# Unread TensorE products in the first waits, and transposing DMAs for the second prompt group of a diffusion-transformer layer

### Which function is being tuned?

```python
def _layer(x, mod, p, ctx_ckv=None, ctx_kr=None, rope=None):
    shift_a, scale_a, gate_a, shift_f, scale_f, gate_f = mod      # SiLU(cond) @ w_mod + b_mod
    h = _rms(x, p['g_attn_pre']) * (1.0 + scale_a) + shift_a
    proj = h @ p['w_in']                                          # cq 256 | ckv 128 | kr 32 | u 512 | v 512
    ...
    q = (_rms(cq, p['g_q']) @ p['w_uq'])                          # 8 heads x (64 + 32)
    ckv = _rms(ckv, p['g_kv'])
    ...
    attn = _attend(q, k, val)
    sgu = _sgu(u, v, p['w_sgu'], p['b_sgu'], p['g_sgu'], p['beta_sgu'])
    mix = jnp.concatenate([attn, sgu], axis=-1) @ p['w_o']
    x = x + gate_a * _rms(mix, p['g_attn_post'])
    h = _rms(x, p['g_ffn_pre']) * (1.0 + scale_f) + shift_f
    f = jnp.square(jax.nn.relu(h @ p['w_ff1'])) @ p['w_ff2']
    x = x + gate_f * _rms(f, p['g_ffn_post'])
    return x, ckv, kr
```

### Which lines change?

Three places. (1) A helper `warm` issues products of 512 columns that nobody reads: 24 after the second modulation product, 21 after the third, 6 ahead of the first latents and 14 behind them. (2) The eight units `h.P1.*` (TensorE, ScalarE, VectorE) go. In their place SyncE issues four transposing DMAs straight from the normalised rows into `HT`, each of 128 rows x 1024 channels. (3) Eight units `ht.P1.*` scale and shift `HT` in place, all on VectorE, at other places of the list; the first waits for the last of the four DMAs.

```diff
-    "h.P1.0 pv.P0.0.0 h.P1.1 or.S.0 den.P0.0 h.P1.2 fin.S.0 h.P1.3 s.P0.2.0 h.P1.4 o.S.1.1 s.P0.3.0 h.P1.5 or.S.1 pv.P0.1.0 sgu.P0.0 den.P0.1 o.S.2.0",
-    "pv.P0.2.0 den.P0.2 s.P0.4.0 h.P1.6 o.S.2.1 pv.P0.3.0 h.P1.7 fin.S.1 s.P0.5.0 den.P0.3 o.S.3.0 aT.P0.0 lat.P1.0 fin.S.2 aT.P0.1 or.S.2 pv.P0.4.0",
+    "pv.P0.0.0 or.S.0 den.P0.0 fin.S.0 s.P0.2.0 ht.P1.0 o.S.1.1 ht.P1.1 s.P0.3.0 ht.P1.2 or.S.1 ht.P1.3 pv.P0.1.0 ht.P1.4 sgu.P0.0 den.P0.1 o.S.2.0 ht.P1.5",
+    "pv.P0.2.0 den.P0.2 s.P0.4.0 ht.P1.6 o.S.2.1 ht.P1.7 pv.P0.3.0 fin.S.1 s.P0.5.0 den.P0.3 o.S.3.0 aT.P0.0 lat.P1.0 fin.S.2 aT.P0.1 or.S.2 pv.P0.4.0",
...
+        def warm(b, key, n):
+
+            claim(b, key)
+            for k in range(n):
+                pe.matmul(b.ap[:, 0:512], ident_bf[:, :], XNB["S"][:, k % 4, 0:512], start=True, stop=True)
+
         first_modulation(0)
         first_h()
-        for j in (2, 1, 3):
-            first_modulation(j)
+        first_modulation(2)
+        warm(Q[7], "warm2", 24)
+        first_modulation(1)
+        warm(Q[7], "warm1", 21)
+        first_modulation(3)
...
         def latent(g, t):
-            if t == 0:
+            if t == 0 and g == "P1":
+                pe.wait_ge(*h_dve.at((g, 7)))
+            if t == 0 and g != "P1":
                 for kc in range(8):
...
+        warm(Q[4], "warmh", 6)
         first_latents()
+        warm(S[0], "warml", 14)
...
+        def scaled_h(g, kc):
+            if kc == 0:
+                dve.wait_ge(*hT_in.at((g, 3)))
+            dve.tensor_scalar(out=HT[g][:, kc, :], in0=HT[g][:, kc, :], scalar1=modA[:, 0, kc, 0:1], scalar2=modB[:, 0, kc, 0:1], op0=ALU.mult, op1=ALU.add).then_inc(
+                h_dve.mark((g, kc)))
...
+        def turned_h(g):
+            p = full_before(g)
+            for i in range(4):
+                if i == 0:
+                    sp.wait_ge(*bank("u.%s.3" % p).full.at(("u", p, 3)))
+                    sp.wait_ge(*bank("v.%s.3" % p).full.at(("v", p, 3)))
+                    sp.wait_ge(*lat_bank(p, 3).full.at(("lat", p, 3)))
+                sp.wait_ge(*xnb_dve.at((g, i)))
+                sp.dma_start_transpose(out=HT[g][:, :, i * 128:(i + 1) * 128], in_=XNB[g][:, i, :]).then_inc(hT_in.mark((g, i), 16), 16)
...
         for j in (10, 11):
             sp.wait_ge(*lat_bank("O", 3).full.at(("lat", "O", 3)))
             gate_spread_dma(j)
+        turned_h("P1")
         latents_out("P1")
```

More of the change, by code:

```diff
@@ L327, in build_program @@
     hid_dve = sig("hid_dve")
+    hT_in = sig("hT_in")
+    h_dve = sig("h_dve")
     turned_in = sig("turned_in")
@@ L565, in normal_h @@
                     assert ("u", "S", 3) in issued and ("lat", "S", 3) in issued
-                if g == "P1":
-                    assert ("u", "P0", 3) in issued and ("lat", "P0", 3) in issued
             claim(b, ("h", g, kc))
@@ L668, in gate_v @@
             if g != "S":
-                pe.wait_ge(*h_bank(g, 7).out_dve.at(("h", g, 7)))
+                pe.wait_ge(*(h_dve.at((g, 7)) if g == "P1" else h_bank(g, 7).out_dve.at(("h", g, 7))))
             for kc in range(8):
@@ L1502, in dve_program @@
         first_lat()
-        do_units({"xn": x_norm, "ctx": context, "m": modulation, "h": normal_h, "lat": latent, "ms": mean_squares, "ln": lat_norm, "lT": turn_latents, "cT": turn_queries,
+        do_units({"xn": x_norm, "ctx": context, "m": modulation, "h": normal_h, "ht": scaled_h, "lat": latent, "ms": mean_squares, "ln": lat_norm, "lT": turn_latents, "cT": turn_queries,
                   "kr": spread_keys, "q": query, "qr": rotated_cos, "qs": rotated_sin, "rq": rotated, "K": keys, "V": values, "vs": value_stats, "vn": value_norm, "sgu": sgu,
```

### What does the profiler show before the change?

The page is one execution under the profiler, slowest core; times in us unless marked ns, Lnnn a source line. Parts: engine busy times, 40 slices in busy tenths (PEclk is TensorE's granted clock), DMA queues, the critical chain, the costliest instruction groups (busy, mean ns, idle before and its releaser), DMA issues.

```text
span 650.4 us, 13104 instructions; the slowest of 8 cores (640.6 to 650.4 us)
## 1 busy us (share of the span) xinstructions
PE 575.1 (88%) x4175; PEld 352.1 (54%) x4175; DVE 322.5 (50%) x731; ACT 288.4 (44%) x620; POOL 38.3 (6%) x83
## 2 busy tenths in 40 slices
PE   2355798888796998979999999999999999999996
PEld 1332454555243543445566666676666666666762
DVE  4617756567366798664532533253353335325332
ACT  3436979764457447653442332252233234224231
POOL 8100100000101001020100000000000000000000
PEclk9857998797797999978999999999999999999999
DMA  8999962678694043979999020013012001101001
GB/s 184 168 165 233 172 170 57 98 110 146 119 198 164 1 87 130 159 122 163 172 171 182 27 78 1 0 66 34 2 55 44 1 1 70 30 1 66 2 1 66
DMA packets 23058, 60.42 MB, mean 93 GB/s; under 512 B 11589, under 2 KB 12857, under 8 KB 18898
## 3 DMA queue, kind: packets, MB, share of 16 engines
q0 software_dynamic: 9072, 48.32, 39.7%
q1 hardware_dynamic: 13922, 11.26, 6.5%
HBM read 86.25 MB, written 6.96 MB: 143 GB/s over the span
## 4 chain that ended last, share of the span: by engine, by line
PE 70%; DMA 10%; issue 6%; DVE 6%; ACT 5%; POOL 2%; DVEq 0%; ACTq 0%; POOLq 0%
PE ps L804 25%; PE ps L818 21%; DMA w_lat_bf<-w_lat 5%; PE ps L775 5%; PE ps L831 4%; DMA xfP<-xp 4%; PE ps L722 2%; PE ps L582 2%; DMA wmB<-w_mod 2%; PE ps L671 1%; PE ps L679 1%; ACT PT L983 1%; PE ps L538 1%; PE ps L746 1%; PE ps L508 1%
## 5 line engine op out<-in xcount | busy, mean ns | idle before, releaser
L804 PE MATMUL ps<-h2T,w 128*128 128x256 bf16 x1536 | 197.6, 275 | 3.6 <-DVE h2T L1493 2.2
L804 PEld LDWEIGHTS ps<-h2T,w 128*128 128x128 bf16 x1536 | 150.0, 98 | 59.6 <-issue 6.3
L818 PE MATMUL ps<-w,hid 128*128 128x512 bf16 x640 | 160.4, 380 | 0.0
L1048 ACT ACTIVATE rl<-ps 128x256 f32<-128x256 f32 x192 | 73.3, 383 | 194.0 <-PE ps L804 189.0
L1513 DVE TENSOR_TENSOR hid<-rl 128x256 bf16<-128x256 f32 x166 | 69.8, 424 | 140.5 <-ACT rl L1048 139.5
L818 PEld LDWEIGHTS ps<-w,hid 128*128 128x128 bf16 x640 | 62.2, 98 | 47.8 <-issue 0.6
L983 ACT ACTIVATE PT<-ps 128x1024 bf16<-128x1024 f32 x56 | 56.1, 1020 | 18.6 <-PE ps L722 9.8
L775 PE MATMUL ps<-w_o_bf,catT 128*128 128x512 bf16 x192 | 49.1, 403 | 0.9 <-issue 0.5
L1056 ACT ACTIVATE junk<-ps 128x512 bf16<-128x512 f32 x24 | 14.4, 601 | 37.3 <-PE ps L818 23.9
L775 PEld LDWEIGHTS ps<-w_o_bf,catT 128*128 128x128 bf16 x192 | 19.1, 102 | 21.9 <-issue 6.1
L1468 DVE TENSOR_TENSOR otmp<-ps,G_a 128x512 f32<-128x512 f32 x24 | 16.6, 690 | 27.7 <-ACT junk L992 27.6
(11 more groups left out here) (285 smaller groups left out, 686.5 us busy)
## 6 DMA issues: line engine op xcount, KB each, us to landing
w<-w_ff POOLq DMA_DIRECT2D x16, 1024.0 KB, 20.1
wmB<-w_mod POOLq DMA_DIRECT2D x8, 1024.0 KB, 10.7
wmA<-w_mod POOLq DMA_DIRECT2D x4, 1024.0 KB, 19.6
xfP<-xp POOLq DMA_DIRECT2D x8, 512.0 KB, 19.0
xfS<-xs POOLq DMA_DIRECT2D x4, 512.0 KB, 7.4
xfO<-xs POOLq DMA_DIRECT2D x4, 512.0 KB, 40.7
w_o_bf<-w_o POOLq DMA_DIRECT2D x1, 2048.0 KB, 17.1
x<-xs POOLq DMA_DIRECT2D x4, 512.0 KB, 7.3
```

The lines of the kernel that those rows point to most:

```text
L804: mm = pe.matmul(b.ap[:, 0:256], w1[fc // 4][:, kc, (fc % 4) * 128:(fc % 4 + 1) * 128], h2T[sg % 2][:, kc, :], start=kc == 0, stop=kc == 7)
L818: mm = pe.matmul(b.ap, hid[r][:, i * 128:(i + 1) * 128], w2[fc // 4][:, fc % 4, half * 512:(half + 1) * 512], start=fc == 0, stop=fc == 31)
L1048: act.activation(out=rl[fc % 2][:, :], in_=b.ap[:, 0:256], func=AF.Relu).then_inc(b.out_act.mark(("f1", sg, fc)))
```

### How long did it take before?

| | before |
|---|---|
| time, median of 3 | 653.05 us |
| profiled execution, its own time | 651.41 us |
| its span on the slowest core (core 2) | 650.4 us |
| spans of the 8 cores | 640.6 to 650.4 us |
| TensorE matmul busy | 575.1 us, 88% |
| VectorE busy | 322.5 us, 50% |
| ScalarE busy | 288.4 us, 44% |

### What was predicted before the run?

Weight waits bound the kernel up to 50 us, TensorE from 200 to 220 us. Unread products (2.5 to 3 us) and turned rows (1.2 us) gave about 3.9 us less: 649.2 us, range 645.5 to 653.0 us.

### Faster or slower?

Faster: a run takes 1.0% less time than it did.

The changed kernel takes 646.42 us against 653.16 us: ratio 0.9896, with a 95% interval of 0.9873 to 0.9918. It is 6.8 us faster.

The account below looks back on a forecast made before the run.

Parts of the forecast that it names:

- 0.8 us for the small transposes: Behind the first latents: 14 unread products keep the clock up for the small transposes, worth about 0.8 us more.
- 1.2 us for the turned rows: Second prompt group: TensorE loses 32 transposes, about 2 us; VectorE gains up to 2.2 us of scalings; counted as 1.2 us.
- 2.5 to 3 us for the unread products: Gain at first latents and small transposes taken as carried on, since the ScalarE and VectorE stage behind starts earlier.
- The latents would take 2.2 us less: First latents, 32 products: 8.21 us at mean clock 0.72 becomes 6.0 us, all at the upper clock level.
- The unread products fit into the waits: Up to 50 us: they fill weight waits of 6.30 and 5.04 us and a short one; nothing won before 41.54 us.
- The way to a slower kernel: Transposing DMAs start near 204 us; landing after 215 us stalls VectorE's first scaling, about 655 us; slower had chance 0.13.

### Why was the prediction right?

The forecast was 649.2 us, range 645.5 to 653.0 us, faster with a chance of 0.75. Measured were 646.42 us against 653.16 us, 0.9896 (0.9873 to 0.9918), and 0.9900 when the same kernel was timed again on another chip. The direction was right, and so were the two main mechanisms. The sum was 3.9 us where 6.8 us came out: the measured time lies near the lower end of the range. One term, 0.8 us for the small transposes, was wrong, and one, 1.2 us for the turned rows, was less than half of what they are worth. That the forecast of 2.5 to 3 us for the unread products comes near the measured 3.3 to 3.5 us is in part luck, as the wrong term is in it.

**The main cause.** Half of the gain is the first latents at TensorE's upper clock: with the unread products alone the kernel took 0.9950 and 0.9946 of the time before (3.3 to 3.5 us). The other half is the relief of TensorE between 200 and 225 us: adding the turned rows (the transposing DMAs with the scalings in place) brings the ratio to 0.990. From the first prompt group's first scores to the second's last latents TensorE's busy time fell from 26.8 to 24.9 us, as the mean over the eight cores, and its waits rose from 1.7 to 2.1 us; no wait there ends with ScalarE. Issuing 32 unread transposes on TensorE again in the changed kernel took everything away, at 1.0001 of the time before, and made that stretch 31.2 us instead of 27.0 us; as this also moved PSUM banks, it shows the direction and not the size.

**The latents would take 2.2 us less.** Right. From first to last start of the 32 products was 8.1 us on average and is 6.3 us in the changed kernel, 5.9 to 6.2 us with the unread products alone. On one core the longest product went from 581 ns to 353 ns with the start unchanged at 41.6 us. The Trainium skill, "TensorE: Matmul & The Clock Gate", section "Back-to-back issue gap", gives the time from one product to the next as its columns over 1.2 GHz at the lower level, and over 2.4 GHz with some 2.5 ns added at the upper one; for 448 columns and 31 steps the second is an estimate of 5.9 us. The traces agree: 5.86 us on four of the eight cores of the changed kernel and on 12 of the 16 profiled with the unread products alone.

**The unread products fit into the waits.** Right for the first two groups: 5.34 us in a wait of 6.30 us, 4.69 us in one of 5.04 us. The latents start at 41.6 us on average before and after. On four of the eight cores they still wait for their weights (0.3 to 1.1 us). On the other four they start within 0.25 us of the six unread products ahead of them, which took 2.72 us on the core where the third modulation weight came late; there those products may have delayed them.

**Small transposes behind the latents at the upper clock would give 0.8 us.** Wrong. The 14 products behind the latents alone left the kernel at 0.9994 (0.9977 to 1.0012), and from the small transposes to the first gate product it took 35.0 us with and without them. A block of four of these transposes did fall from 0.59 to 0.38 us. But that stage is bound by ScalarE and VectorE: from 60 to 70 us, before the change, they are busy 9.29 and 9.56 of 10 us, TensorE 6.10 us (core 2; TensorE, its weight loads, VectorE, ScalarE, GpSimd, clock, DMA share, GB/s):

```profile
60.00:70.00 10.00, 6.10 (x30) 2.04 (x30) 9.56 (x20) 9.29 (x19) 0.00 (x0) 1.00 1.03 169
```

**Turned rows would give 1.2 us.** Mis-sized. The stretch from the first prompt group's first scores to the second's last latents went from 28.4 to 27.0 us (26.7 us when profiled again), 1.4 to 1.7 us, and in the timings the turned rows are worth about 0.5%, 3 us, on top of the unread products. The forecast counted TensorE's 2 us, which is the 1.9 us measured, against up to 2.2 us more of VectorE's work. It left out that a scaling in place is cheaper than one out of PSUM (406 against 541 ns): VectorE's busy time in the stretch rose by 0.7 us. It also left out that what follows gets shorter too: from that stretch to the feed-forward part it is 0.6 to 0.8 us less in the two profiles of the changed kernel. What is left of the 3 us over the 2.0 to 2.6 us seen in the traces was not assigned.

**The way to a slower kernel.** The forecast had VectorE stand still only if the DMAs landed after 215 us. They landed at 199.9 to 208.2 us on the eight cores, and VectorE stood 0.9 to 2.4 us for them all the same, because the list asks for the first scaling so early; TensorE waited up to 1.5 us behind it, on average 0.5 us. The forecast treated the two edits as independent, and there it failed: with the turned rows alone the stand was 1.5 to 3.3 us and the kernel won nothing (1.0013 and 0.9993 on two chips). Asking for the scalings a few units later in that kernel cut the stand to at most 1.2 us and gave 0.9941. In the changed kernel the same move gave 0.9878 against 0.9900, which the intervals do not separate.

### What carries over to other kernels?

A wait for weights ahead of a dense TensorE stage can be filled with unread products if they end before the weights arrive; look first whether TensorE sets the pace of the stage behind, since products that only warm up a stage bound by ScalarE or VectorE win nothing. When a DMA takes over work of an engine, the first wait for it in an in-order engine's list decides what is won: put other work of that engine ahead of it, as many microseconds as issue and landing take (here 7.3 us from the first of four issues to the last landing). Two edits that touch different stages need not add, so time each alone before crediting it.

### What did the hardware show that was not expected?

- Four transposing DMAs of 128 x 1024 values were issued in 5.4 to 5.7 us in the kernels that also have the 65 unread products (32 cores profiled), and one of the 128 landed 4 us or more after its issue (half of them within 3.3 us). In the kernels without those products they took 5.95 to 6.67 us to issue (24 cores), and 52 of the 96 landed after 4 us or more. On all of the latter cores, and on none of the former, one instruction transfer of 0.02 MB fell between them. Extra TensorE instructions 150 us earlier, and the 2 us that they win, tell the two sets apart. The Trainium skill, "Runtime: NRT & Kernel Launch", section "Instruction fetch mechanics", says that an engine's sequencer refills its instructions in 16 KiB blocks of 256 through its own DMA queue, at a cost that is mostly hidden. The size agrees with the 16,384 bytes seen, and the 256 instructions with one transfer for about 255 of TensorE's; with the unread products the second transfer of that queue comes at 43.3 us instead of 59.1 us, as one of TensorE's instructions would. That such a transfer causes the delay beside transposing DMAs is argued from the 56 profiled cores and was not tried by itself.
- The record of the granted clock can read 1.00 over a stretch in which products take 581 ns instead of 353 ns (core 3 of the kernel before, 26 to 52 us).
- Adding 32 unread transposes, with a PSUM bank for each four of them, cost 4.2 us in a stretch of 27 us: 2.8 us of TensorE's busy time and 1.4 us of waits, on average.
